# Waits for low parts at the products that read them, and weight splits one x block earlier

## What was changed

For x blocks 2 to 6 TensorE's first product (high by high) waits for the high part of its weight piece instead of the low part. The wait for the low weights stands at the product that reads them, and so does the wait for low x. For block 2 the low x product now comes before the low weights product. In SPLITS weight piece 2 moves from behind x block 4 to behind x block 3, and piece 3 from behind x block 6 to behind x block 5.

```diff
-SPLITS = [(1, []), (2, [1]), (3, []), (4, [2]), (5, []), (6, [3]), (7, [])]
+SPLITS = [(1, []), (2, [1]), (3, [2]), (4, []), (5, [3]), (6, []), (7, [])]
...
             for k in range(2, KT - 1):
                 pe.wait_ge(sem("x_hi_ready"), k + 1)
-                pe.wait_ge(sem("w_lo_ready"), k // 2 + 1)
+                pe.wait_ge(sem("w_hi_ready"), k // 2)
                 product(range(8), k, x_hi, w_hi)
-                product(range(8), k, x_hi, w_lo)
-                pe.wait_ge(sem("x_lo_ready"), k + 1)
-                product(range(8), k, x_lo, w_hi)
+                for x, w in ((x_lo, w_hi), (x_hi, w_lo)) if k == 2 else ((x_hi, w_lo), (x_lo, w_hi)):
+                    pe.wait_ge(sem("x_lo_ready" if x is x_lo else "w_lo_ready"), k + 1 if x is x_lo else k // 2 + 1)
+                    product(range(8), k, x, w)
             pe.wait_ge(sem("x_lo_ready"), KT)
```

## The computation

```python
def project(x, g, w_in, b_f):
    z = jnp.einsum('btd,de->bte', rmsnorm(x, g), w_in)
    aq, ak, av, af, bq, bk, bv = jnp.split(z, SPLIT_POINTS, axis=-1)
    ...
```

## Baseline

| what | value |
|---|---|
| time, median of 3 runs | 410.11 us (409.49 to 413.04) |
| profiled execution, its time | 408.48 us |
| profiled execution, span of the slowest core (core 5) | 406.7 us |
| span of the other cores | 402.4 to 403.7 us |
| TensorE busy on core 5 | 393.3 us (97% of the span) |
| VectorE busy on core 5 | 182.7 us (45%) |
| ScalarE busy on core 5 | 136.9 us (34%) |
| GpSimd busy on core 5 | 47.3 us (12%) |

### One profiled run, no edit

One profiled execution on the slowest core, in us unless ns is written; L12 is line 12 of the kernel. 1 busy time (PEld: TensorE's weight loads), 2 busy tenths in 40 slices (PEclk: granted clock), 3 DMA queues, 4 the chain that ended last, 5 costly groups with the idle time before them and its releaser, 6 DMA issues.

```text
span 406.7 us, 8646 instructions; the slowest of 8 cores (402.4 to 406.7 us)
## 1 busy us (share of the span) xinstructions
PE 393.3 (97%) x3551; PEld 370.2 (91%) x3551; DVE 182.7 (45%) x577; ACT 136.9 (34%) x320; POOL 47.3 (12%) x86
## 2 busy tenths in 40 slices
PE   7999999999999999998998999899999999999996
PEld 6999999999999999966786759899999999999986
DVE  2664062223542124458971641467565656100174
ACT  3642764330030002256651224453333323211161
POOL 2330073040010040061220000000000000000000
PEclk9899999999999999999998999999999999999999
DMA  7948903263354159459889916999888888889501
GB/s 182 294 153 207 315 14 106 84 189 116 111 163 140 63 115 300 156 157 262 245 286 324 307 65 201 290 367 349 292 294 288 280 273 268 273 277 315 178 2 53
DMA packets 29318, 84.96 MB, mean 209 GB/s; under 512 B 4004, under 2 KB 11368, under 8 KB 27872
## 3 DMA queue, kind: packets, MB, share of 16 engines
q1 hardware_dynamic: 27552, 75.07, 58.2%
q0 software_dynamic: 1584, 9.34, 7.6%
q10 hardware_dynamic: 144, 0.02, 0.1%
HBM read 82.93 MB, written 1.48 MB: 208 GB/s over the span
## 4 chain that ended last, share of the span: by engine, by line
PE 91%; DVE 4%; DMA 2%; ACT 2%; issue 2%; SPq 0%; DVEq 0%; ACTq 0%
PE pp L1006 34%; PE pp L628 29%; PE pp L699 5%; PE pp L688 4%; PE pp L1017 2%; PE pp L796 2%; PE pp L851 2%; DMA x_in<-in_x_t 2%; PE pp L822 1%; PE pp L831 1%; PE pp L868 1%; PE pp L1027 1%; PE pp L765 1%; PE pp L987 1%; PE pp L777 1%
## 5 line engine op out<-in xcount | busy, mean ns | idle before, releaser
L628 PE MATMUL pp<-x_hi,w_hi 128*128 128x344 f32 (+1 forms) x144 | 46.6, 324 | 0.0
L628 PE MATMUL pp<-x_hi,w_lo 128*128 128x344 f32 (+1 forms) x144 | 46.0, 319 | 0.0
L628 PE MATMUL pp<-x_lo,w_hi 128*128 128x344 f32 (+1 forms) x144 | 45.9, 319 | 0.0
L1006 PE MATMUL pp<-xg,table 128*128 128x134 f32 (+1 forms) x368 | 43.4, 277 | 0.0
L1006 PEld LDWEIGHTS pp<-xg,table 128*128 128x128 f32 x368 | 42.7, 189 | 0.0
L628 PE MATMUL pp<-w_hi,x_hi 128*128 128x256 f32 (+1 forms) x136 | 38.4, 282 | 0.0
L1321 ACT ACTIVATE conv<-up,taps 128x134 f32<-128x134 f32 x44 | 21.7, 499 | 49.2 <-DVE up L1802 49.2
L628 PE MATMUL pp<-w_hi,x_lo 128*128 128x256 f32 (+1 forms) x136 | 38.3, 282 | 0.0
L628 PE MATMUL pp<-w_lo,x_hi 128*128 128x256 f32 (+1 forms) x136 | 38.2, 281 | 0.0
L1181 ACT ACTIVATE probs<-probs,neg_max 128x1024 f32<-128x1024 f32 (+1 forms) x16 | 15.0, 937 | 56.7 <-DVE neg_max L1537 56.7
L1006 PE MATMUL pp<-xg,tw_l 128*128 128x134 f32 (+1 forms) x288 | 33.8, 276 | 0.0
(11 more groups left out here) (281 smaller groups left out, 711.4 us busy)
## 6 DMA issues: line engine op xcount, KB each, us to landing
table<-in_w_up SPq DMA_DIRECT2D x22, 512.0 KB, 5.1
tw_l<-in_w_up SPq DMA_DIRECT2D x16, 512.0 KB, 6.2
w_raw<-in_w_kv SPq DMA_DIRECT2D x20, 256.0 KB, 6.4
x_in<-in_x_rows SPq DMA_DIRECT2D x8, 512.0 KB, 8.7
table<-forget_rows SPq DMA_DIRECT2D x8, 512.0 KB, 6.1
table<-in_w_down SPq DMA_DIRECT2D x8, 512.0 KB, 4.6
x_in<-in_x_t SPq DMA_DIRECT2D x6, 514.0 KB, 8.7
table<-in_w_out SPq DMA_DIRECT2D x6, 512.0 KB, 13.9
```

What stands on the lines that cost most here:

```text
L628: ins = nc.tensor.matmul(out, a[p], b[q], start=first and part == 0, stop=last and part == 2)
L1006: last = nc.tensor.matmul(out, slot_of(i)[:, k, :], moving[:, k, :], start=(first and k == 0), stop=(last_part and k == kn - 1))
```

## Expected

TensorE was taken to bound the kernel where the change acts; half of the 0 to 1.45 us gain, 0.7 us or 0.2%, with no product, byte or instruction added, gave 409.4 us, between 407.8 and 411.3.

## On the chip

Change in run time: -0.62%.

The kernel with the change took 407.85 us (median of 20 runs) against 410.44 us for the kernel before (20 runs). The ratio is 0.9938, with a 95% interval of 0.9918 to 0.9957: about 2.5 us faster (0.0062 x 410), and by the interval at least 1.8 us.

A forecast was written before the change was run, and what follows sets the result against it.

The forecast's parts named there:

- The idle time in the first chunk: First values chunk, core 4: block 2 starts 0.75 us sooner, block 4 another 0.70 us; up to 1.45 us together.
- The slowest core has no idle time, so count half: First chunk, core 5, slowest in the profiled execution: gain nil, so half of 0 to 1.45 us counted, 0.7 us.
- The earlier fetch as a danger: Next chunk's weights and x rows, fetched earlier, delay the last x blocks on cores without slack: about 413.0 us.

## Looking back

### Why the prediction was right in its range and too small in its gain

The prediction gave 409.4 us, from 407.8 to 411.3, leaning faster, with 0.93 for a time within 1%. The kernel took 407.85 us, 0.6% less than before. Direction and class hold, and the range only just held. The size does not: 0.7 us was forecast, with 1.45 us as the most that could come, and about 2.5 us came. That the range held is in part luck, as most of the gain came by a path that the forecast did not add up. The main cause of the gain is the earlier fetch of the next chunk's weights and of the x rows, which the earlier weight splits bring: with these splits alone the kernel took 407.10 us, 0.9948 of the kernel before, and with the same splits and the fetch held back 408.45 us, 1.0002.

**The idle time in the first chunk.** The prediction saw block 2 start 0.75 us and block 4 0.70 us late on a core that starts early, and expected both to go. In the trace they went: this core's first chunk took 21.1 us instead of 22.4. But the prediction took this for the gain of the kernel. With the moved waits alone the kernel took 409.3 us, 1.0011 of the kernel before (0.998 to 1.0041): nothing. On two cores TensorE, earlier by 0.6 and 1.5 us, met a PSUM bank at the end of the second values chunk that VectorE empties only behind the row norms. It waited 2.3 and 2.1 us there, and its granted clock fell from 1.00 to 0.50 behind the wait, which on the first of them cost 1.7 us more.

**The slowest core has no idle time, so count half.** The prediction took half of 1.45 us because the slowest core of the profiled execution had no idle time between its products. It had none indeed, before and after. It was slow because it started late and its granted clock fell twice in each kernel, at the start and at 220 us (before) or 184 us (after), where the change does nothing. But the slowest core is not the same in each run; what counts is how often a core falls behind. On one chip 23% of all core spans of the kernel before were 406 us or more, and 3% of those with the earlier splits alone. In the execution with the moved waits alone the slowest core, at 406.8 us, was one that had started early and then waited for that bank. That core also lost clock near 184 us. One profiled execution could not show how often this happens.

**The earlier fetch as a danger.** This is the step that failed. The prediction named the earlier fetch of the next weights and of the x rows as the way to a slower end, by delaying the last x blocks. It is the main cause of the gain instead. The earlier weight splits free the weight buffers sooner; the next weights and, behind them, the x rows are loaded sooner, and the row norms were ready at 50.1 us in the mean of the cores instead of 51.7 (on one core at 46.9 instead of 51.2). With the earlier splits alone the kernel took 407.1 us, 0.9948 of before (0.9919 to 0.9977), though its first chunk was no shorter. With the same splits and the fetch held to its old moment it took 408.45 us, 1.0002 (0.9973 to 1.0031). No delayed x block showed in the traces of the change: from block 3 on the first chunk ran without a gap on all cores.

**What is shown and what is argued.** That the earlier fetch carries the gain of the earlier splits is shown by these two runs, each against the kernel before beside it, though on two chips and with intervals that barely overlap. A third run points the same way: both parts of the change with the fetch held back took 408.61 us on the chip on which the splits alone took 407.10. That the fetch pays through the row norms is shown only in part. With the moved waits alone two cores waited long for the bank (2.1 and 2.3 us), and in the two executions with the fetch held back three did (1.9, 2.9 and 3.2 us); the granted clock halved behind all five waits, and in each of these three executions a core that waited was the slowest. With the earlier fetch no core waited more than 0.3 us. But in the one trace of the kernel before only one core waited, for 1.0 us, its clock stayed at 1.00, and it was not the slowest. So how much of the 2.5 us goes through the row norms stays open. With only the row norms made early, by loading a quarter of each row tile into the kernel before (its norms are then wrong), the ratio was 0.9978 (0.9955 to 1.0), about 0.9 us. A possible reading is two limits in series, the idle time in the first chunk and the bank at the end of the second, where lifting one alone gives little. The moved waits alone (1.0011) and the early row norms alone (0.9978) fit this; the earlier splits alone (0.9948) fit it badly, as they gained all of it without a shorter first chunk. Whether the earlier weights bring something of their own was not tried.

### What to carry to other kernels

Before you count a gain in one stage, look for the next point where the same engine meets another chain, and read the slack there on every core: a gain that only brings the engine sooner to a late result is no gain. When a change moves the work that frees a buffer, follow the queue that refills the buffer to its end; in an in-order queue of loads everything behind it moves along, and that can be worth more than what the change was read to do. When the metric is the slowest of several cores, compare the spans of all cores over several runs, and not one profiled execution.

### What the hardware showed that I had not expected

A short wait can cost nearly double. At the end of the second chunk a wait of 1.0 us left TensorE's granted clock at 1.00; behind waits of 1.9, 2.1, 2.3, 2.9 and 3.2 us it fell to 0.50, the lower of its two levels, though TensorE was fully busy again. On the core that waited 3.2 us it stood at 0.50 to 0.53 in three windows of 2 us and at 0.77 in the next:

```profile
56.00:58.00 2.00, 0.00 (x0) 1.00 0.01 4
58.00:60.00 2.00, 0.91 (x4) 0.53 0.00 0
60.00:62.00 2.00, 2.00 (x11) 0.50 0.00 0
62.00:64.00 2.00, 2.00 (x12) 0.50 0.00 0
64.00:66.00 2.00, 2.00 (x21) 0.77 0.04 8
```

The third and fourth of these lines have 11 and 12 matmuls in 2 us, where the busy windows at full clock have 17 or more.

The length of the wait alone does not tell whether the clock falls. With some rows fetched ahead of the weights, one core waited 2.3 us and its clock fell to 0.59 and 0.55 in the two windows behind, while two others waited 2.5 and 2.8 us and kept 1.00. The core that waited 2.8 us (windows, TensorE):

```profile
32.00:34.00 2.00, 0.22 (x2) 1.00 0.28 60
34.00:36.00 2.00, 2.00 (x20) 1.00 0.69 177
```

The cores also start the same program's first product at different moments, from 6.2 to 8.8 us in the execution before and from 6.5 to 9.2 us after, and the late ones have all their operands when they come to the next blocks. Some late ones pay in another way: on the core that started at 8.56 us before, the granted clock fell to 0.50 in the first products. So an idle time at the start of a kernel shows on some cores only, and on others in the next run.
